# Eight experts instead of six run through three sets of weight slots, and the sets' order changes

## The chip, the cores and the metric

The kernel runs on one core of one Trainium2 chip. The metric is the time of one execution in microseconds, as the device measures it; several executions are made and their median counts. The profile is taken from one more execution of the same program.

The core has a matrix engine (PE, with its weight loads shown as PEld), three engines for elementwise work (DVE, ACT, POOL), and SP, which here does nothing but issue DMAs. Sixteen DMA engines carry all transfers of the core: the weights that SP asks for, the gathers and scatters that POOL asks for, and the instruction blocks that the engines run from.

## The reference

Two layers are applied to 512 sample tokens and 128 prompt tokens of width 1024. Each layer is a mixer (a recurrence with differential attention in layer 0, a gated DeltaNet with grouped-query attention in layer 1) and then a mixture of 16 experts. The change touches the mixture alone:

```python
def expert_choice_ffn(h, router_w, w1, w3, w2):
    n = B * T
    cap = max(1, EC_CAPACITY_FACTOR * n // N_EXPERTS)      # 64 sample rows, 16 prompt rows
    aff = softmax(xf @ router_w)                           # (n, 16)
    gate, idx = lax.top_k(aff.T, cap)                      # each expert picks its rows
    xe = xf[idx]
    hid = silu(xe @ w1) * (xe @ w3)                        # 1024 -> 512, for each expert
    ye = (hid @ w2) * gate                                 # 512 -> 1024
    out = zeros.at[idx].add(ye)
```

All of it is float32. Each expert has three weight matrices of 2 MB (w1, w3, w2), so a layer reads 16 x 3 of them, 48 loads and 100.7 MB, and uses each once.

## The kernel before

**Slots and sets.** Weights wait in nine slots of 2 MB: slots 0 to 2 are the `ring` tensor, slots 3 to 8 lie in the `arena` tensor. For the experts, three slots make a set, one slot each for w1, w3 and w2: set 0 is the first arena set (slots 3, 4, 5), set 1 the second arena set (6, 7, 8), set 2 the ring (0, 2, 1). `FIRST` names the set of each of the first experts, `TURN` the two sets that the rest alternate between; `set_of(e)` gives the set of expert e. Before the change the first six experts use sets 0, 2, 1, 0, 2, 1, and experts 6 to 15 use sets 2, 1, 2, 1 and so on. Set 0 is not used after expert 3.

**SP.** One stream of loads, in program order (`load_stream`, L1811, and `experts_stream`, L1871). `load_expert` (L1847) first waits until the expert that used the slot last has been computed from it (for w1 until its w1 matmuls are done, for w3 its w3 matmuls, for w2 its w2 matmuls), then issues the DMA at L1860. Because SP issues in order, a load that waits holds back every load behind it. With three sets in turn the slot's last user is the expert three places earlier; with two sets it is the expert two places earlier. At the start of a layer's mixture the order is: expert 0 (set 0), two matrices into set 1, three into the ring, then slot 8, the third matrix of set 1, which has to wait for rows that pass through the same bytes (`load_behind_rows`, L1862), then expert 3 and on.

**PE.** `moe_pe` (L1612) runs the experts one behind the other. As the trace counts them, an expert is 128 + 128 matmuls with w1 and w3 (L1648), eight transposes of the next expert's gathered rows (L1631), 16 matmuls of w2 for the sample rows (L1660) and 32 for the prompt rows (L1665); listings of the built program show half as many at L1648, L1660 and L1665. PE waits for each matrix to land. The first `len(FIRST)` experts are written out one by one, then a hardware loop (L1674) runs over pairs of experts, and the last two experts are written out again:

```python
            for e in range(len(FIRST)):
                expert(*by_itself(e), by_itself(e + 1))
            with pe.Fori(0, TURNS - 1) as r:
                expert(*in_loop(r, 0), in_loop(r, 1))
                expert(*in_loop(r, 1), in_loop(r + 1, 0))
            expert(*by_itself(NE - 2), by_itself(NE - 1))
            expert(*by_itself(NE - 1), None)
```

ACT and DVE follow the same division (`moe_act_run` L1682, `moe_dve` L1715), and SP has its own loop at L1888; its loads of the first loop turn are written out (L1884) because their distance to the slot's last user can differ. `TURNS` is half of the experts that are not in `FIRST`: 5, so PE's loop runs four turns, over experts 6 to 13.

**POOL** gathers each expert's rows three experts ahead into `xe[set]` and adds its result rows to HBM from `ye[set]` (`moe_pool`, L1760). After layer 0's last scatter ACT reads the summed rows back (`gather_sum_act`, L1894), and layer 1 begins; its first weight chunks go into the ring as soon as the ring's last expert is done with it (L1818).

Of the kernel before, what the change touches and what calls it, by code (L numbers as in the profile page):

```python
# [34 lines left out]
NE, CAPS, CAPP = 16, 64, 16  # L35
# [43 lines left out]
def build(nc, io, outs):  # L79
    with ExitStack() as ctx:  # L80
# [5 lines left out]
        def S(name):  # L86
            if name not in sems:
                sems[name] = ctx.enter_context(nc.semaphore("s_" + name))
            return sems[name]

        PSUM = ctx.enter_context(nc.psum_tensor("pairs", [P, 4, 1024], F32))
        pair_full = [S(f"pair_full{i}") for i in range(4)]
# [87 lines left out]
        def filled(eng, name):  # L180
            pair, n = units.of[name]
            eng.wait_ge(pair_full[pair], n)
            return PSUM[:, pair, :]
# [56 lines left out]
        first_slots = [0, 1, 2, 0, 1, 2, 0, 2, 1, 2, 2, 0, 2, 2, 2, 1, 2, 2, 2, 0, 1, 2, 6, 7, 0, 2, 1]  # L240

        SETS = ((3, 4, 5), (6, 7, 8), (0, 2, 1))
        FIRST, TURN = (0, 2, 1, 0, 2, 1), (2, 1)
        set_of = lambda e: FIRST[e] if e < len(FIRST) else TURN[(e - len(FIRST)) % 2]

        before = lambda e: sum(set_of(x) == set_of(e) for x in range(e))
# [8 lines left out]
        def by_itself(e):  # L255
            return e, set_of(e), before(e)
# [20 lines left out]
        def chunk_src(c):  # L277
            kind, l, a, b = c
            if kind == "mod":
                return io["w_mod"][l][:, 1024 * a + 512 * b:1024 * a + 512 * b + 512], 512  # L280
            if kind == "in":
                w = io["w_in_ab" if l == 0 else "w_in_cd"][0]
                n = min(512, w.shape[1] - 512 * a)
                return w[:, 512 * a:512 * a + n], n
            return io["w_out"][l][:, 512 * a:512 * a + 512], 512

        def chunk(c):

            n = chunk_src(c)[1]
            return slots[slot_of[c][0]][:, 0:KD * n].rearrange("p (k n) -> p k n", n=n)  # L290
# [13 lines left out]
        moe_base = {}  # L304
# [15 lines left out]
        def setup_late_dma(act):  # L320
            q = S("late_here")
            act.dma_start(rope[:, :, :], io["rope"].rearrange("(t p) n -> p t n", p=P)).then_inc(q, 16)
            for i, j, c in ((2, 5, 0), (3, 4, 0), (2, 4, CK), (3, 5, CK)):
                act.dma_start(cst[c:c + CK, i, :], io["consts"][j, c:c + CK, :]).then_inc(q, 16)
            act.dma_start(cst[:, 4, :], io["consts"][6]).then_inc(q, 16)
            act.dma_start(dk_c[:, :], io["cache_diff_k"][0, 0].rearrange("t h c d -> t (h c d)")).then_inc(q, 16)
            act.dma_start(dv_c[:, :], io["cache_diff_v"][0, 0].rearrange("t h d -> t (h d)")).then_inc(q, 16)
            act.wait_ge(S("wr_zero"), 1)
            for l in range(2):
                act.dma_start(wr[:, l, :, 0:NE], io["router_w"][l].rearrange("(k p) e -> p k e", p=P)).then_inc(q, 16)  # L330
# [4 lines left out]
        def setup_gates_dma(act):  # L335
            q = S("late_here")
            for r in range(2):
                for i, w in enumerate(("lru_wa", "lru_wi")):
                    for half in range(2):
                        src = io[w][0, r].rearrange("(t h) c d -> h c t d", h=2)[half]  # L340
                        act.dma_start(wg[64 * half:64 * half + 64, 2 * r + i, :, 64 * half:64 * half + 64],
                                      src).then_inc(q, 16)
# [3 lines left out]
        def layer1_consts_dma(sp):  # L346
            q = S("consts_here")
            sp.dma_start(rope, io["rope"].rearrange("(t p) n -> p t n", p=P)).then_inc(q, 16)
            for c, parts in ((0, ((0, 0, 1), (1, 2, 4), (3, 7, 19))),
                             (CK, ((0, 0, 1), (1, 3, 4), (2, 2, 3), (3, 13, 19), (9, 7, 13)))):  # L350
                for i, a, b in parts:
                    sp.dma_start(cst64[c:c + CK, i:i + b - a, :],
                                 io["consts"][a:b, c:c + CK, c:c + CK].rearrange("n p m -> p n m")).then_inc(q, 16)
            sp.dma_start(sdel, io["state_delta"][0, 0].rearrange("r h k v -> k (r h) v")).then_inc(q, 16)
# [1247 lines left out]
        PER = (1, 1, 2, 2)  # L1602
# [204 lines left out]
        def read_by_now(sp, c):  # L1807
            u = chunk_last[c]
            (b_filled if u[0] == "late" else filled)(sp, u)

        def load_stream(sp):  # L1811
            for c, s, prev in loads:
                if c[0] != "experts":
                    if prev is not None:
                        if prev[0] == "experts":
                            l = prev[1]
                            pair = 1 + SETS[2].index(s)
                            sp.wait_ge(pair_full[pair], moe_base[l][pair] + (NE - 1) * PER[pair])  # L1818
                        else:
                            read_by_now(sp, prev)  # L1820
                    if c == chunks[0][1]:
                        sp.wait_ge(S("x_here"), 16 * NT)
                    if c == chunks[1][1]:
                        sp.wait_ge(S("m_quarter3"), 16)
                    src, n = chunk_src(c)
                    sp.dma_start(chunk(c), src.rearrange("(k p) n -> p k n", p=P)).then_inc(w_here[s], 16)
                    if c == chunks[1][2]:
                        layer1_consts_dma(sp)
                    if c == ins[0][0]:
                        setup_late_dma(sp)  # L1830
                        sp.wait_ge(S("zeroed"), 2)
                        setup_gates_dma(sp)
                    if c == wouts[c[1]][1]:

                        filled(sp, ("dyT", ST) if c[1] == 0 else ("cyT", 3))
                        sp.wait_ge(S("caches"), (48, 96)[c[1]])
                    if c in (all_mods[16], wouts[1][1]):
                        l = 0 if c == all_mods[16] else 1
                        for j in range(3):
                            load_expert(sp, l, by_itself(0), j, False)  # L1840
                        if l == 1:
                            for j in range(2):
                                load_expert(sp, 1, by_itself(2), j, False)
                else:
                    experts_stream(sp, c[1], prev)

        def load_expert(sp, l, at, j, wait):  # L1847

            base = moe_base[l]
            i, p, _ = at  # L1850
            s = SETS[p][j]
            if wait:
                pair = 1 + j
                sp.wait_ge(pair_full[pair], i * PER[pair] + (base[pair] + (1 - wait) * PER[pair]))
            w = (W1, W3, W2)[j][l]
            if j == 2:
                dst, src = slots[s].rearrange("p (k n) -> p k n", n=D), w[:, bass.ds(i * FT, FT), :]
            else:
                dst, src = slots[s].unsqueeze(1), w[:, bass.ds(i, 1), :]
            sp.dma_start(dst, src).then_inc(w_here[s], 16)  # L1860

        def load_behind_rows(sp, l):  # L1862
            if l == 0:
                for t in range(2, NT):
                    row_landed(sp, 0, t)
            else:
                for p in range(3):
                    sp.wait_ge(S(f"out_room{p}"), 16)
            load_expert(sp, l, by_itself(2), 2, False)

        def experts_stream(sp, l, prev):  # L1871
            if l == 0:
                for j in range(2):
                    read_by_now(sp, prev[SETS[1][j]])
                    load_expert(sp, 0, by_itself(2), j, False)
            for j in sorted(range(3), key=lambda j: chunks[l].index(prev[SETS[2][j]])):
                read_by_now(sp, prev[SETS[2][j]])
                load_expert(sp, l, by_itself(1), j, False)
            load_behind_rows(sp, l)
            for e in range(3, len(FIRST)):  # L1880
                for j in range(3):
                    load_expert(sp, l, by_itself(e), j, 3)
            n = len(FIRST)
            for q in range(2):  # L1884
                back = n + q - max(x for x in range(n + q) if set_of(x) == set_of(n + q))
                for j in range(3):
                    load_expert(sp, l, in_loop(0, q), j, back)
            with sp.Fori(1, TURNS) as r:  # L1888
                for q in range(2):
                    for j in range(3):  # L1890
                        load_expert(sp, l, in_loop(r, q), j, 2)
# [1220 lines left out]
```

## Time and profile before

| what | us |
|---|---|
| median of 3 runs (1717.93 to 1721.51) | 1719.07 |
| the profiled execution | 1721.0 |
| its span, first to last instruction | 1719.2 |
| PE busy | 1564.9 (91%) |
| DVE busy | 667.8 (39%) |
| ACT busy | 427.0 (25%) |
| POOL busy | 253.6 (15%) |

The DMAs moved 325.53 MB, 189 GB/s over the whole span; in the two stretches of the span in which the experts run (about 495 to 770 us and 1436 to 1705 us) it is 350 GB/s and more. The expert weights are 96 loads of 2048 KB, issued at one line. PE is busy nearly everywhere, but the page says itself that a busy PE is not PE at its peak, so what bounds a stretch has to be read from the waits in that stretch. In the listings of instructions in order of time a row has its start, its length, the engine, the line, the operation, the tiles and the count; a bracket behind it gives the idle time of the engine before the row and what ended it, and "issue" there means that PE waited for nothing that the profile names.

### The profile page before, as it was taken

Reading aid. Unit: us, or ns where it says so; the run is one execution under the profiler, and the core shown is the slowest. Engines: PE = TensorE matmul, PEld = TensorE weight load, DVE = VectorE, ACT = ScalarE, POOL = GpSimd, SP = SyncE. Lnnn points to the kernel's source line nnn. Section 1 sums busy time; section 2 is a strip of 40 time slices with the busy share of each in tenths; the row PEclk is TensorE's granted clock in tenths of the full one; section 3 lists DMA queues with packets and bytes.
Section 4 is the critical chain, followed back from the end, with each engine's and each line's share of the span. In section 5 each row is a group of like instructions: output and inputs, shape, how many; then the busy total and the mean of one; then the engine's idle time right before and its main releaser. Section 6 shows DMA issues by size and latency. Waiting matters only on the chain.

```text
span 1719.2 us, 40115 instructions
## 1 busy us (share of the span) xinstructions
PE 1564.9 (91%) x17826; PEld 1030.3 (60%) x17826; DVE 667.8 (39%) x1414; ACT 427.0 (25%) x734; POOL 253.6 (15%) x263
## 2 busy tenths in 40 slices
PE   5999989989979999889999989888888998999995
PEld 2554435655546777656555558666666556676764
DVE  3543584651431111113029736634454143222221
ACT  3245413540411111113010236442232032000000
POOL 0000000000001111100000026154452002121221
PEclk9999999999989999997999999999899999999998
DMA  9535444034599899985112100011112627999995
GB/s 344 179 139 184 159 153 105 1 121 173 207 364 343 291 371 381 378 316 173 49 63 84 52 1 2 1 42 62 51 51 102 254 84 275 376 322 380 378 382 182
DMA packets 89922, 325.53 MB, mean 189 GB/s; under 512 B 11556, under 2 KB 17304, under 8 KB 81592
## 3 DMA queue, kind: packets, MB, share of 16 engines
q1 hardware_dynamic: 75824, 284.80, 43.9%
q0 software_dynamic: 9648, 32.65, 6.9%
q10 hardware_dynamic: 4312, 6.03, 1.0%
q8 instruction: 112, 1.84, 0.4%
q14 instruction: 26, 0.21, 0.0%
HBM read 301.30 MB, written 22.16 MB: 188 GB/s over the span
## 4 chain that ended last, share of the span: by engine, by line
PE 64%; DMA 9%; DVE 7%; issue 3%; ACT 2%; POOL 0%; POOLq 0%; DVEq 0%; SPq 0%; ACTq 0%
PE pairs L225 19%; PE pairs L1648 11%; PE pairs L1660 6%; DMA arena<-in_exp_w 5%; DMA ring<-in_exp_w 3%; PE pairs L1665 3%; PE pairs L371 2%; PE pairs L1264 2%; PE pairs L1631 1%; PE pairs L1278 1%; PE pairs L2209 1%; PE pairs L2189 1%; PE pairs L2172 1%; PE pairs L2415 1%; PE pairs L1925 1%
## 5 line engine op out<-in xcount | busy, mean ns | idle before, releaser
L225 PE MATMUL pairs<-hT,ring 128*128 128x128 f32 (+1 forms) x1120 | 306.0, 435 | 2.2 <-ACT hT L385 2.2
L225 PEld LDWEIGHTS pairs<-hT,ring 128*128 128x128 f32 x1120 | 170.3, 192 | 138.4 <-issue 138.3
L385 ACT ACTIVATE arena<-pairs 128x512 f32<-128x512 f32 (+6 forms) x214 | 124.6, 598 | 372.0 <-PE pairs L225 126.1
L1648 PE MATMUL pairs<-arena 128*64 128x80 f32 x4608 | 169.6, 235 | 14.9 <-issue 8.7
L1648 PEld LDWEIGHTS pairs<-arena 128*64 128x64 f32 x4608 | 164.8, 139 | 24.1 <-issue 20.4
L225 PE MATMUL pairs<-ring,hT 128*128 128x512 f32 (+1 forms) x448 | 178.4, 557 | 0.0
L225 PEld LDWEIGHTS pairs<-ring,hT 128*128 128x128 f32 x448 | 84.3, 190 | 90.1 <-issue 87.1
L1648 PE MATMUL pairs<-arena,ring 128*64 128x80 f32 x3584 | 129.0, 233 | 5.5 <-issue 3.3
L1648 PEld LDWEIGHTS pairs<-arena,ring 128*64 128x64 f32 x3584 | 125.5, 137 | 12.8 <-issue 12.6
L1723 DVE TENSOR_TENSOR arena<-arena,pairs 128x160 f32<-128x160 f32 x64 | 20.6, 322 | 255.3 <-PE pairs L1648 255.3
L385 DVE COPY arena<-pairs 128x512 f32<-128x512 f32 (+7 forms) x37 | 25.2, 703 | 125.3 <-PE pairs L225 120.4
L1351 DVE SCALAR_TENSOR_TENSOR xT<-pairs,modt,xT 128x512 f32<-128x512 f32 x24 | 18.0, 750 | 142.3 <-PE pairs L225 124.5
L1660 PE MATMUL pairs<-arena 128*64 128x512 f32 x288 | 67.5, 611 | 6.3 <-DMA arena<-in_exp_w 6.3
L1693 ACT ACTIVATE arena<-pairs 128x320 f32<-128x320 f32 x32 | 14.0, 438 | 229.9 <-PE pairs L1648 229.9
L1688 ACT ACTIVATE arena<-pairs 128x640 f32<-128x640 f32 x32 | 22.5, 704 | 193.3 <-PE pairs L1631 193.3
L676 ACT ACTIVATE arena<-xT 128x640 f32<-128x640 f32 x32 | 23.3, 736 | 158.0 <-DVE xT L1354 138.6
L371 PE MATMUL pairs<-cst 128*128 128x512 f32 x110 | 56.9, 660 | 3.1 <-DVE hT L1744 2.2
L2138 POOL TENSOR_TENSOR arena<-arena,sm 128x640 f32<-128x640 f32 (+1 forms) x40 | 43.1, 1082 | 89.2 <-DVE sm L2105 89.2
L2841 POOL TENSOR_TENSOR arena<-ring,arena 128x256 f32<-128x256 f32 x60 | 44.0, 750 | 80.0 <-DVE ring L2736 51.9
L1660 PE MATMUL pairs<-ring,arena 128*64 128x512 f32 x224 | 53.5, 621 | 1.6 <-DMA ring<-in_exp_w 1.5
L1772 POOL DMA_INDIRECT hT<-h_rows,arena x32 | 29.6, 924 | 163.6 <-PE pairs L1631 127.9
L493 PE MATMUL pairs<-ring,csil 128*32 128x512 f32 x288 | 40.8, 688 | 11.0 <-DVE modt L593 6.7
(410 smaller groups left out, 2210.8 us busy)
## 6 DMA issues: line engine op xcount, KB each, us to landing
arena<-in_exp_w SPq DMA_DIRECT2D x54, 2048.0 KB, 18.9
ring<-in_exp_w SPq DMA_DIRECT2D x42, 2048.0 KB, 17.4
ring<-in_w_mod SPq DMA_DIRECT2D x22, 2048.0 KB, 8.1
ring<-in_w_in_ab SPq DMA_DIRECT2D x5, 2048.0 KB, 13.4
ring<-in_w_in_cd SPq DMA_DIRECT2D x5, 2048.0 KB, 7.9
ring<-in_w_out SPq DMA_DIRECT2D x4, 2048.0 KB, 10.9
h_rows<-arena POOLq DMA_DIRECT2D x10, 512.0 KB, 3.7
arena<-in_w_mod SPq DMA_DIRECT2D x2, 2048.0 KB, 10.4
```

What stands on the lines that cost most here:

```text
L225: last = pe.matmul(out, lhs(k), rhs(k), start=(k == 0), stop=(k == KD - 1))
L371: pe.matmul(ps[:, 0:512], ident, cst[:, 0:4, :].rearrange("p a b -> p (a b)"), start=True, stop=True)
L385: return eng.activation(dst, src, ACT.Copy) if eng is nc.scalar else eng.tensor_copy(dst, src)
L493: last = pe.matmul(ps[32 * q:32 * q + 32, 0:512], csil[:, k, :], w[:, k, :], start=(j == 0), stop=(j == 1))
L676: act.activation(sq_all[:, k, :] if (l, n) == (1, 0) else sq[:, k % 2, :], xT[:, k, :], ACT.Square).then_inc(S("sq"), 1)
L1264: pe.matmul(ps[:, 0:512], q, k[:, 0:512], start=True, stop=True)
L1648: last = pe.matmul(lin_of(j, f)[c:c + 64, :], w[:, k, f * P + c:f * P + c + 64], rhs, start=(k == 0), stop=(k == KD - 1))
L1660: last = pe.matmul(y_sample[h], hid[:, f, 0:CAPS], w2[:, f, 512 * h:512 * h + 512], start=(f == 0), stop=(f == FT - 1))
L1665: last = pe.matmul(y_prompt[q], hid[:, f, CAPS:CAP], w2[:, f, 256 * q:256 * q + 256], start=(f == 0), stop=(f == FT - 1))
L1772: g.indirect_dma_start(xe[p], None, DR["h", l], off(e)).then_inc(S(f"gathered{p}"), 16)
L2138: g.tensor_tensor(p, p, rsum(j, e).broadcast_to((P, n)), ALU.mult).then_inc(S("g_norm"), 1)
L2841: g.tensor_tensor(am64(j), a64(j), over_heads(C64[f"level{e}{s}"]), ALU.mult).then_inc(S(f"dl_am{e}"), 1)
```

## The change

`FIRST` becomes 0, 1, 2, 0, 1, 2, 0, 1 and `TURN` becomes 2, 0. Eight experts instead of six go through the three sets in turn, and the loop then alternates between the ring and the first arena set; set 1 is not used after expert 7. The sets come in the order first arena, second arena, ring. The other lines of the diff follow from this: expert 1 and expert 2 exchange their sets, so the calls that load them name the expert by its set, and the wait of the next layer's first chunks is written for the ring's last expert (14 before and after).

```diff
-        FIRST, TURN = (0, 2, 1, 0, 2, 1), (2, 1)
+        FIRST, TURN = (0, 1, 2, 0, 1, 2, 0, 1), (2, 0)
...
-                            sp.wait_ge(pair_full[pair], moe_base[l][pair] + (NE - 1) * PER[pair])
+                            last = max(e for e in range(NE) if set_of(e) == 2)
+                            sp.wait_ge(pair_full[pair], moe_base[l][pair] + (last + 1) * PER[pair])
...
-                                load_expert(sp, 1, by_itself(2), j, False)
+                                load_expert(sp, 1, by_itself(FIRST.index(1)), j, False)
...
-            load_expert(sp, l, by_itself(2), 2, False)
+            load_expert(sp, l, by_itself(FIRST.index(1)), 2, False)
...
-                    load_expert(sp, 0, by_itself(2), j, False)
+                    load_expert(sp, 0, by_itself(FIRST.index(1)), j, False)
...
-                load_expert(sp, l, by_itself(1), j, False)
+                load_expert(sp, l, by_itself(FIRST.index(2)), j, False)
```

On SP, in layer 0, this is what stands from the third matrix of set 1 to SP's loop before the change (a row with x2 is w1 and w3 of an expert, the row of form 128x4x1024 behind it its w2; `arena` and `ring` tell the set):

```order
L1860 DMA arena<-in_exp_w 128x4x1024
L1860 DMA arena<-in_exp_w 128x4096 x2
L1860 DMA arena<-in_exp_w 128x4x1024
L1860 DMA ring<-in_exp_w 128x4096 x2
L1860 DMA ring<-in_exp_w 128x4x1024
L1860 DMA arena<-in_exp_w 128x4096 x2
L1860 DMA arena<-in_exp_w 128x4x1024
L1860 DMA ring<-in_exp_w 128x4096 x2
L1860 DMA ring<-in_exp_w 128x4x1024
L1860 DMA arena<-in_exp_w 128x4096 x2
L1860 DMA arena<-in_exp_w 128x4x1024
L1888 UNCONDITIONAL_BRANCH
```

These are slot 8 and then experts 3 to 7; experts 6 and 7, the last two, go to the sets of experts 4 and 5. On SP after the change, from expert 6 to the loop:

```order
L1861 DMA arena<-in_exp_w 128x4096 x2
L1861 DMA arena<-in_exp_w 128x4x1024
L1861 DMA arena<-in_exp_w 128x4096 x2
L1861 DMA arena<-in_exp_w 128x4x1024
L1861 DMA ring<-in_exp_w 128x4096 x2
L1861 DMA ring<-in_exp_w 128x4x1024
L1861 DMA arena<-in_exp_w 128x4096 x2
L1861 DMA arena<-in_exp_w 128x4x1024
L1889 UNCONDITIONAL_BRANCH
```

Experts 6 to 9 now stand here: 6 goes to the set of expert 3, 7 to that of 4, 8 to that of 5 and 9 to that of 6; the loop begins with expert 10, which goes to the set of expert 8.

On PE, in layer 0, at the end of the written-out experts (L1648 is w1 and w3, L1631 the next expert's transposes, L1660 and L1665 w2):

```order
@@ -307,4 +311,8 @@
 L1660 MATMUL pairs<-ring,arena 64x512 x8
 L1665 MATMUL pairs<-ring,arena 16x256 x16
+L1648 MATMUL pairs<-arena 64x80 x128
+L1631 MATMUL pairs<-cst,hT 128x80 x8
+L1660 MATMUL pairs<-arena 64x512 x8
+L1665 MATMUL pairs<-arena 16x256 x16
 L1648 MATMUL pairs<-arena 64x80 x128
 L1631 MATMUL pairs<-cst,hT 128x80 x8
```

A written-out expert has been added here, and another earlier in the sequence; the loop behind them keeps its two experts and runs three turns instead of four. The matmuls of an expert are the same.

## Rows read from the trace of the kernel before

**Rows 1.** Windows: stretch, PE, PEld, DVE, ACT, POOL busy, PEclk, DMA share, GB/s.
```profile
562.00:574.00 12.00, 12.00 (x213) 8.08 (x211) 2.25 (x5) 2.24 (x4) 2.33 (x2) 1.00 0.40 116
584.00:763.00 179.00, 167.18 (x3394) 127.95 (x3384) 28.27 (x66) 25.78 (x42) 22.93 (x19) 1.00 1.02 379
```

**Rows 2.** SP in order of time, 553 to 574 and 1488 to 1510: start, length.
```profile
553.47 0.38 SPq L1860 DMA_DIRECT2D arena<-in_exp_w  x1
573.83 0.33 SPq L1860 DMA_DIRECT2D ring<-in_exp_w  x1
...
1488.11 0.38 SPq L1860 DMA_DIRECT2D arena<-in_exp_w  x1
1509.04 0.33 SPq L1860 DMA_DIRECT2D ring<-in_exp_w  x1
```

**Rows 3.** DMA issues of the same four moments: KB, us from issue to landing.
```profile
arena<-in_exp_w SPq DMA_DIRECT2D x1, 2048.0 KB, 16.0
ring<-in_exp_w SPq DMA_DIRECT2D x1, 2048.0 KB, 9.5
...
arena<-in_exp_w SPq DMA_DIRECT2D x1, 2048.0 KB, 19.5
ring<-in_exp_w SPq DMA_DIRECT2D x1, 2048.0 KB, 10.6
```

**Rows 4.** PE in order of time, layer 0, experts 4 to 8.
```profile
569.14 9.07 PE L1648 MATMUL pairs<-arena,ring 128*64 128x80 f32 x256
...
584.62 5.54 PE L1648 MATMUL pairs<-arena 128*64 128x80 f32 x153
...
600.55 7.89 PE L1648 MATMUL pairs<-arena,ring 128*64 128x80 f32 x221
...
617.09 5.75 PE L1648 MATMUL pairs<-arena 128*64 128x80 f32 x160
624.62 3.54 PE L1648 MATMUL pairs<-arena 128*64 128x80 f32 x96 [1.77 <-issue]
...
634.57 5.62 PE L1648 MATMUL pairs<-arena,ring 128*64 128x80 f32 x156
```

**Rows 5.** PE in order of time, layer 0, expert 10 and the end.
```profile
665.53 9.07 PE L1648 MATMUL pairs<-arena,ring 128*64 128x80 f32 x256
...
742.99 1.19 PE L1648 MATMUL pairs<-arena,ring 128*64 128x80 f32 x28 [0.71 <-issue]
...
762.64 5.30 PE L1660 MATMUL pairs<-arena 128*64 128x512 f32 x16 [2.22 <-DMA arena<-in_exp_w]
767.87 1.92 PE L1665 MATMUL pairs<-arena 128*16 128x256 f32 x32
```

**Rows 6.** PE in order of time, layer 1, experts 4 to 8.
```profile
1504.35 9.07 PE L1648 MATMUL pairs<-arena,ring 128*64 128x80 f32 x256
...
1519.83 4.51 PE L1648 MATMUL pairs<-arena 128*64 128x80 f32 x124
...
1538.54 6.86 PE L1648 MATMUL pairs<-arena,ring 128*64 128x80 f32 x191
...
1555.39 4.78 PE L1648 MATMUL pairs<-arena 128*64 128x80 f32 x131
...
1574.04 2.16 PE L1648 MATMUL pairs<-arena,ring 128*64 128x80 f32 x56
```

**Rows 7.** PE in order of time, layer 1, expert 10 and the end.
```profile
1605.01 1.19 PE L1648 MATMUL pairs<-arena,ring 128*64 128x80 f32 x28
...
1699.45 3.65 PE L1660 MATMUL pairs<-arena 128*64 128x512 f32 x16 [1.74 <-DMA arena<-in_exp_w]
1703.03 1.92 PE L1665 MATMUL pairs<-arena 128*16 128x256 f32 x32
```

**Rows 8.** DMA queues from 565 to 636, then 565 to 738: packets, MB, share.
```profile
q8 instruction: 11, 0.18, 1.0%
...
q8 instruction: 11, 0.18, 0.4%
```

## The prediction, made before the changed kernel was run

> **What bounds the kernel now.** I read the two expert stretches and nothing else, because the change moves nothing outside them. First the windows: the DMA engines' share of busy time. From 584 to 763 us in layer 0 it is 1.02, 379 GB/s, with PE waiting only in part of that time; from 562 to 574 us it is 0.40 [rows 1]. So the loads run at the engines' full rate, but for one hole. Then SP's listing and the landing times say what the hole is. In layer 0 the w2 of expert 5 is issued at 553.47 and lands 16.0 us later, at 569.5; the next load, w1 of expert 6, is issued at 573.83 and lands 9.5 us later, at 583.3 [rows 2, 3]. It was held until the w1 matmuls of expert 4 were done, which began at 569.14 [rows 4], since expert 6 is the first that shares its set with the expert two places ahead. Layer 1 has the same hole: landings at 1488.11 + 19.5 = 1507.6 and 1509.04 + 10.6 = 1519.6 [rows 2, 3], expert 4 starting at 1504.35 [rows 6].
>
> Then the ends. In both layers PE's last wait is for the last w2: 2.22 us until 762.64 in layer 0, 1.74 us until 1699.45 in layer 1 [rows 5, 7]. Each layer's experts therefore end when the stream of loads ends, plus what PE does with the last matrix (to 767.87 + 1.92 = 769.8 and to 1703.03 + 1.92 = 1704.95). From the first load behind the hole to the last there are 29 intervals: (762.6 - 583.3) / 29 and (1699.4 - 1519.6) / 29, both 6.2 us a load.
>
> PE is close behind. An expert with no wait takes 15.48 us (584.62 - 569.14, and 1519.83 - 1504.35) [rows 4, 6], and three loads take 18.6. PE starts with full sets and so falls on the stream only at the end: from expert 10 on six experts would take 92.9 us, and take 104.3 (769.8 - 665.53) and 99.9 (1704.95 - 1605.01) [rows 5, 7]. What PE can give back by faster data is at most 11.4 and 7.0 us.
>
> **A second limit on PE.** In the experts written out and in the first turn of the loop, PE stops for "issue". The starts of experts 5, 6, 7 and 8 in layer 0 are 15.93, 16.54 and 17.48 apart, with one stop of 1.77 us at 624.62 [rows 4]: 0.45, 1.06 and 2.00 more than 15.48, 1.17 in the mean. In layer 1 they are 18.71, 16.85 and 18.65 apart [rows 6]: 3.23, 1.37 and 3.17 more, 2.59 in the mean. Experts 8 and 9 together, in the loop's second turn, take 30.96 and 30.97 us (665.53 - 634.57, 1605.01 - 1574.04) [rows 4 to 7], twice 15.48: no stop at all. The instruction queue says why I think it is code that PE waits for: 11 blocks of 16 KB from 565 to 636 us, and still 11 from 565 to 738 [rows 8]. Blocks arrive for written-out experts and the loop's first turn, and none for its repeats. Every block shares the sixteen engines with the weights.
>
> **The change part by part.** Removed: the wait of experts 6, 7, 8 and 9 for the expert two places ahead; they wait for three places ahead. In layer 0, w1 of expert 6 then waits for expert 3, done before 569.14, so it can be queued before expert 5's w2 has landed. It lands one interval after it, 569.5 + 6.2 = 575.7 instead of 583.3: 7.6 us. In layer 1 it is 1519.6 - 1507.6 - 6.2 = 5.8 us. The stream has no other hole, so its end moves by the same: PE would end at 762.2 and 1699.1 if data alone bound it.
>
> Moved: the start of two-set turns, to expert 10, whose w1 waits for expert 8's w1 matmuls. In layer 0 expert 9's w2 lands at 569.5 + 12 x 6.2 = 643.9, and expert 8's w1 is done a quarter of an expert or so behind 634.57, with what is added below about 641: released before the stream runs dry, no new hole. In layer 1 the landing is at 1582.0 and expert 8's w1 done at about 1574.04 + 4.65 + 2.6 = 1581.3 (4.65 us is half of the 9.07 row, with its delay); landing 10.6 us later it is 3.7 us behind the stream's 1588.2. That leaves 1702.8 for the data in layer 1 at worst, and it does not decide (below).
>
> Added: experts 6 and 7 stand written out, 8 and 9 become the loop's first turn, and two experts fewer run in repeats. So 8 and 9, which had no stop, now fetch code beside a full stream. No row shows these two so; their price lies between 0 (experts 4 in both layers, written out, 15.48) and 3.2 each (the worst above). I take the mean of experts 5 to 7 of the same layer, which are nearest in place and in load: 2.3 us for the two in layer 0, 5.2 in layer 1. In layer 0 the hole lay over experts 4 and 5 and kept the engines free; with data in its place I give these two the mean as well, 2 x 1.17 - 0.45 = 1.9 more. PE's own end is then 665.5 + 2.3 + 1.9 + 92.9 + 1.0 (stops of the two last, written-out experts, 0.71 of it at 742.99 [rows 5]) = 763.6 in layer 0, and 1605.0 + 5.2 + 92.9 + 0.2 = 1703.3 in layer 1.
>
> Exchanged: experts 1 and 2 swap sets. SP's issues keep their order and waits up to expert 5; what differs is that expert 1's w2 is now the load behind the rows. It is still issued before expert 3's loads, which wait for expert 0's matmuls, and expert 1 reads its w2 a whole expert later; cover of more than 10 us, cost nothing. If the cover failed PE would stop once, by the few us that are short. POOL's gathers and ACT's and DVE's loops follow the sets; a gather's buffer is free earlier. The ring's last expert is 14 as before, so layer 1's first chunks go out at the same place.
>
> The sum: the later of the two ends counts. Layer 0: 763.6 against 769.8, 6.2 us less. Layer 1: 1703.3 against 1704.95, 1.6 us less. Together 7.8, taken as 8. What follows each end (reading the sums back; the last scatter) starts from it and moves with it. The profiled execution would go from 1721.0 to 1713; it is 1.9 over the median of the runs, 1719.07, and from that I predict **1711 us**.
>
> **Rivals.** (1) Code costs nothing: PE's blocks come in time once the stream is smooth. Then the data's ends hold: 7.6 + 5.8 = 13.4 us less, 1705.7. For it: expert 4 had no stop in either layer. Against it: six of six experts 5 to 7 had one. The Trainium skill ("Runtime: NRT & Kernel Launch", section Instruction fetch mechanics) states this rival as a rule: crossing a 16 KiB block is mostly hidden, a branch out of the window is what stalls, and full unrolling is preferred. By that rule written-out experts cost no more than looped ones and the time would be 1705.7; the trace has the stops in the written-out code and none in the repeats, so I give it little.
>
> (2) Code eats the gain: at 2.3 us for each of experts 4 to 9 in layer 0 ((769.8 - 1.0 - 92.9 - 662.0) / 6, 662.0 being 665.5 without its 3.5 us of stops) and 2.4 in layer 1 the ends stay where they are: 1719. Layer 1's mean of 2.59 is already there, layer 0's is half of it.
>
> (3) Slower: PE becomes the bound from expert 4 to the end, because blocks that compete with a stream without holes come later than they did. It decides from the 2.3 and 2.4 us just worked out. At 3.2 us each, the worst seen, layer 0 ends at 662.0 + 6 x 3.2 + 92.9 + 1.0 = 775.1 and layer 1 at 1597.2 + 19.2 + 92.9 + 0.2 = 1709.5: 9.9 us more, 1729.
>
> (4) The change doesn't do what it says: the hole only moves to expert 10, and the stream ends where it did, 1719. It needs expert 8 to be done some 6 us later than worked out, which is PE behind by as much.
>
> **How the numbers follow.** The forecast has 0.55, rival 1 0.17, rival 2 0.16, rival 3 0.07, rival 4 0.05. A measurement of this kernel can tell about 0.2%, 3.4 us, from no change. The forecast reaches from 1707 to 1716 (layer 1's code at 0 to 2.59 us, layer 0's at 0.6 to 1.7), nearly all of it faster; with rival 1 that is 0.72 faster, 0.21 the same (rivals 2 and 4), 0.07 slower. The range goes from 1704, below rival 1, up to 1719, which holds half of rivals 2 and 4.
>
> **What would show it.** Right: no low slice in the DMA share between experts 5 and 6; the w1 of expert 6 issued before expert 5's w2 lands; more "issue" stops in experts 6 to 9 of each layer, some 1 us an expert in layer 0 and 2 to 3 in layer 1; waits for weights from expert 11 on that are shorter or gone; four experts' more instruction blocks in all, about 10 of 16 KB. Wrong: a new low slice at expert 10; experts 8 and 9 at 15.48 us (rival 1); starts of experts 4 to 9 more than 17.8 us apart (rivals 2 and 3); a stop of expert 1 at its w2.

## The result and the profile after

The changed kernel takes 1702.7 us in the median of four runs (1700.49 to 1709.0), beside 1718.5 for the kernel before: ratio 0.9909, 95% interval 0.9887 to 0.9931. That is 15.8 us less, twice the 7.8 of the sum and 1.3 us below the range's low end. Nine later runs of the same kernel give 1705.6 (1698.39 to 1715.98), ratio 0.9927 (0.9902 to 0.9952), 12 to 14 us less.

The profiled execution took 1709.0 us, the slowest of its four, with a span of 1707.2. SP in order of time, as in [rows 2] (start, length):

```profile
551.62 0.38 SPq L1861 DMA_DIRECT2D ring<-in_exp_w  x1
556.18 0.33 SPq L1861 DMA_DIRECT2D arena<-in_exp_w  x1
```

The DMA issue of the first of these, with the time to its landing at the end, as in [rows 3]:

```profile
ring<-in_exp_w SPq DMA_DIRECT2D x1, 2048.0 KB, 16.3
```

The windows, as in [rows 1] (stretch, PE, PEld, DVE, ACT, POOL busy, PE's clock, DMA share, GB/s), three of layer 0 and one of layer 1:

```profile
562.00:574.00 12.00, 12.00 (x250) 8.73 (x248) 1.98 (x5) 2.15 (x4) 2.34 (x2) 1.00 1.03 407
584.00:640.00 56.00, 52.57 (x1093) 40.92 (x1089) 9.37 (x22) 7.96 (x13) 8.43 (x7) 1.00 1.02 372
640.00:650.00 10.00, 9.31 (x146) 6.06 (x145) 0.64 (x2) 1.39 (x2) 0.91 (x1) 1.00 0.98 356
...
1501.00:1510.00 9.00, 8.47 (x238) 8.22 (x236) 2.25 (x5) 0.44 (x1) 3.65 (x3) 1.00 1.00 394
```

Layer 1's hole in the kernel before, for the last of these:

```profile
1502.00:1510.00 8.00, 8.00 (x198) 6.49 (x196) 3.42 (x6) 0.44 (x1) 2.72 (x2) 1.00 0.55 160
```

Expert 5's w2 is issued at 551.62 and lands 16.3 us later, at 567.9; expert 6's w1 is issued at 556.18, long before that, where it was issued 4.3 us after it. The stretch that held the hole has a DMA share of 1.03 instead of 0.40 [rows 1], in layer 1 it is 1.00 instead of 0.55, and no new hole stands before expert 10 (0.98 from 640 to 650).

PE in layer 0, experts 4 to 10 and the end, as in [rows 4, 5] (start, length, line, count of matmuls, in brackets the idle time before the row and its cause):

```profile
566.97 7.55 PE L1648 MATMUL pairs<-arena 128*64 128x80 f32 x211
575.38 1.81 PE L1648 MATMUL pairs<-arena 128*64 128x80 f32 x45 [0.86 <-issue]
...
583.59 5.54 PE L1648 MATMUL pairs<-arena,ring 128*64 128x80 f32 x153
...
609.67 1.39 PE L1648 MATMUL pairs<-arena 128*64 128x80 f32 x33 [1.49 <-issue]
...
624.60 3.40 PE L1648 MATMUL pairs<-arena 128*64 128x80 f32 x91 [1.18 <-issue]
...
634.41 8.31 PE L1648 MATMUL pairs<-arena,ring 128*64 128x80 f32 x233
643.41 1.05 PE L1648 MATMUL pairs<-arena,ring 128*64 128x80 f32 x23 [0.69 <-issue]
...
650.86 6.17 PE L1648 MATMUL pairs<-arena 128*64 128x80 f32 x172
657.56 3.12 PE L1648 MATMUL pairs<-arena 128*64 128x80 f32 x84 [0.53 <-issue]
...
667.09 1.12 PE L1648 MATMUL pairs<-arena,ring 128*64 128x80 f32 x26
...
758.21 1.92 PE L1665 MATMUL pairs<-arena 128*16 128x256 f32 x32
```

PE in layer 1, where experts 4 and 10 begin and expert 15 ends:

```profile
1501.09 6.99 PE L1648 MATMUL pairs<-arena 128*64 128x80 f32 x194
...
1599.84 0.36 PE L1648 MATMUL pairs<-arena,ring 128*64 128x80 f32 x4
...
1691.04 1.92 PE L1665 MATMUL pairs<-arena 128*16 128x256 f32 x32
```

All that PE waits for in layer 0 from 560 to 761 us, and then in layer 1 from 1500 to 1694 us (line, cause: us in total, times, longest):

```profile
PE pairs L1648 <- issue: 6.2, 8, 1.5
...
PE pairs L1648 <- issue: 3.6, 5, 0.9
PE pairs L1631 <- issue: 1.5, 1, 1.5
```

No row for a weight is left. Expert 10 begins at 667.09 and expert 15 ends at 760.13, 93.0 us for six experts against 104.3. In layer 1 expert 4 begins at 1501.09, expert 10 at 1599.84, and the end is at 1692.96. The profile's instruction queue shows 122 blocks instead of 112.

Lengths of the stretches, from the starts of experts 0, 4 and 10 and the end of 15 in the listings in order of time:

| us | layer 0: 0 to 3 | 4 to 9 | 10 to 15 | layer 1: 0 to 3 | 4 to 9 | 10 to 15 |
|---|---|---|---|---|---|---|
| before | 72.1 | 96.4 | 104.3 | 64.6 | 100.7 | 99.9 |
| after | 66.8 | 100.1 | 93.0 | 68.1 | 98.8 | 93.1 |
| after, second profile | 70.0 | 98.8 | 92.9 | 67.1 | 99.5 | 93.3 |

The stretches are 18.0 us shorter in the first profile after, 16.3 in the second. The first shows only 12.0 less in the span because it gives back 3.1 us ahead of layer 0's experts and 3.0 between the layers; there, from 996 to 1006 us, the granted clock was at 0.50, where the profile before has 1.00.

### The profile page after: what moved, and what is told of

Same layout as the page of the kernel before. It is cut to its first block, busy times and chain, and to the rows that moved or that the text cites. A ratio compares the mean times of both kernels' runs of the same rounds, so it can differ in the third digit from the quotient of the medians.

```text
span 1707.2 us, 39998 instructions
## 1 busy us (share of the span) xinstructions
PE 1571.3 (92%) x17826; PEld 1034.9 (61%) x17826; DVE 667.8 (39%) x1414; ACT 426.9 (25%) x734; POOL 253.5 (15%) x263
## 4 chain that ended last, share of the span: by engine, by line
PE 73%; DVE 7%; issue 3%; ACT 1%; DMA 1%; POOL 0%; POOLq 0%; DVEq 0%; ACTq 0%
PE pairs L225 19%; PE pairs L1648 17%; PE pairs L1660 7%; PE pairs L1665 3%; PE pairs L1631 2%; PE pairs L371 2%; PE pairs L1264 2%; PE pairs L2416 1%; PE pairs L2210 1%; PE pairs L2190 1%; PE pairs L1278 1%; PE pairs L2173 1%; PE pairs L1926 1%; PE pairs L762 1%; PE pairs L2427 1%
## 5 line engine op out<-in xcount | busy, mean ns | idle before, releaser
L1648 PE MATMUL pairs<-arena 128*64 128x80 f32 x5120 | 186.8, 235 | 9.7 <-issue 8.0
L1648 PEld LDWEIGHTS pairs<-arena 128*64 128x64 f32 x5120 | 181.7, 138 | 19.7 <-issue 17.2
L1648 PE MATMUL pairs<-arena,ring 128*64 128x80 f32 x3072 | 111.0, 233 | 5.8 <-issue 5.8
L1648 PEld LDWEIGHTS pairs<-arena,ring 128*64 128x64 f32 x3072 | 107.9, 137 | 12.1 <-issue 12.1
L1660 PE MATMUL pairs<-arena 128*64 128x512 f32 x320 | 74.8, 610 | 0.0
L1688 ACT ACTIVATE arena<-pairs 128x640 f32<-128x640 f32 x32 | 22.5, 704 | 193.1 <-PE pairs L1631 193.1
L371 PE MATMUL pairs<-cst 128*128 128x512 f32 x110 | 60.8, 698 | 3.2 <-DVE hT L1744 2.3
L1587 POOL DMA_DIRECT2D h_rows<-arena x10 | 5.4, 538 | 295.7 <-ACT arena L385 295.7
## 6 DMA issues: line engine op xcount, KB each, us to landing
arena<-in_exp_w SPq DMA_DIRECT2D x60, 2048.0 KB, 18.8
ring<-in_exp_w SPq DMA_DIRECT2D x36, 2048.0 KB, 18.7
```

Source lines behind the costliest of these rows:

```text
L371: pe.matmul(ps[:, 0:512], ident, cst[:, 0:4, :].rearrange("p a b -> p (a b)"), start=True, stop=True)
L1648: last = pe.matmul(lin_of(j, f)[c:c + 64, :], w[:, k, f * P + c:f * P + c + 64], rhs, start=(k == 0), stop=(k == KD - 1))
L1660: last = pe.matmul(y_sample[h], hid[:, f, 0:CAPS], w2[:, f, 512 * h:512 * h + 512], start=(f == 0), stop=(f == FT - 1))
```

## The experiments

**The added code without the third set.** The sets stay as they were before the change, and eight experts are written out; expert 6 waits for expert 4 again.

```diff
-        FIRST, TURN = (0, 1, 2, 0, 1, 2, 0, 1), (2, 0)
+        FIRST, TURN = (0, 2, 1, 0, 2, 1, 2, 1), (2, 1)
...
-                    load_expert(sp, l, by_itself(e), j, 3)
+                    load_expert(sp, l, by_itself(e), j, e - max(x for x in range(e) if set_of(x) == set_of(e)))
```

The second pair of lines makes each load wait for the slot's last user, however far back it is; the four other kernels below that change only `FIRST` and `TURN` have it too, shown there as "...".

> Eight experts are written out as in the changed kernel, but with the sets of the kernel before (0, 2, 1, 0, 2, 1, 2, 1, then 2, 1 in turn), so expert 6 still waits for the expert two places ahead. It separates the cost of the added code from the gain of the third set. Theory A (blocks of code that come late cost PE 1 to 2.6 us for each added written-out expert): experts 8 and 9, which took 15.48 us each before, take 1 to 2.6 us more each in both layers, but the loads still end where they ended, so PE only waits less for them at the end, and the time stays within 2 us of the kernel before, 1717 to 1721. Theory B (code comes in time, it costs nothing): experts 8 and 9 stay at 15.48 us and the time is that of the kernel before, 1718.5. Theory C (the gain comes from writing the code out and not from the sets): the time falls to about 1703.

Measured: 1721.0, ratio 1.0003 (0.9985 to 1.0022). The hole is there (0.42 from 562 to 574). Experts 8 and 9 of layer 0 in order of time, with their new stops:

```profile
643.99 1.05 PE L1648 MATMUL pairs<-arena,ring 128*64 128x80 f32 x23 [1.32 <-issue]
...
658.69 3.13 PE L1648 MATMUL pairs<-arena 128*64 128x80 f32 x84 [1.07 <-issue]
```

They take 17.1 and 16.8 us in layer 0, 16.6 and 17.3 in layer 1, where they took 15.48 each. The code costs 1.1 to 1.8 us an expert, and as long as the loads bound the end, it doesn't show in the time: theory A. The gain is not the code's, so it is the sets'.

**The order of the sets alone.** Six experts, new order.

```diff
-        FIRST, TURN = (0, 1, 2, 0, 1, 2, 0, 1), (2, 0)
+        FIRST, TURN = (0, 1, 2, 0, 1, 2), (1, 2)
...
```

> The new order of the sets alone: 0, 1, 2, 0, 1, 2 written out, then 1 and 2 in turn, so six experts in three sets as before, with experts 1 and 2 in each other's set. Experts 0 to 3 of layer 0 took 72.1 us in the profile before and 66.8 in the one after. Theory A (that is the clock: the granted clock was 0.50 from 527 to 534 us before and not after, and it comes and goes with the execution): the time is that of the kernel before, 1717 to 1720, and the hole in the stream behind expert 5 is there. Theory B (the exchange of the sets makes the first experts faster): 3 to 5 us less, about 1714.

Measured: 1719.95, ratio 1.0009 (0.9988 to 1.003): theory A. The profiled execution, 1714.34 us, was the fastest of its ten; it has 66.5 us for experts 0 to 3 of layer 0, as after the change, but the median shows no time gained. Part of what these four take goes with the clock: before, the granted clock from 528 to 533 us was 0.50 and expert 1's w2 took 5.97 us; after, 1.00 and 3.65. The second profile of the changed kernel has the low clock there for a part (0.71 in the mean) and 70.0 us. The clock is not all of it. Leaving out the kernels that change the loads or the loop, experts 0 to 3 of layer 0 take 68.3 to 72.1 us in the four profiles with the old order and 66.4 to 70.0 in the six with the new one, and PE's stop in expert 1 is 2.0 to 3.2 us in the four and 1.2 to 2.2 in the six. So a gain of some us in these four experts from the new order is not excluded.

**The changed kernel again.**

> The changed kernel once more, for a second profile and more times. If the granted clock of one execution made the differences outside the experts 4 to 15, then experts 4 to 9 again take 0.8 to 1.5 us over 15.48 in the mean, PE again waits for no weights from expert 4 on, and experts 0 to 3 of layer 0 lie anywhere between 66 and 73 us with the low clock in them or not. If experts 0 to 3 are faster by the change itself, they take 66 to 68 us again. Time 1700 to 1705.

Measured: 1705.6, 0.6 us above the band. Experts 4 to 9 take 98.8 and 99.5 us, 1.0 and 1.1 each over 15.48; between 565 and 760 us PE's waits are 5.0 us of issue stops and nothing else (in layer 1 one wait of 0.3 us for a w2 is left); experts 0 to 3 of layer 0 lie between the two earlier profiles. That goes with the clock, as far as one more profile can say.

**Eight experts in the old order.**

```diff
-        FIRST, TURN = (0, 1, 2, 0, 1, 2, 0, 1), (2, 0)
+        FIRST, TURN = (0, 2, 1, 0, 2, 1, 0, 2), (1, 0)
...
```

> Eight experts in three sets in the old order: 0, 2, 1, 0, 2, 1, 0, 2, then 1 and 0 in turn; the ring is free after expert 7. Theory A (the order of the sets does nothing, the third set for experts 6 to 9 does it all): the time of the changed kernel within 3 us, 1700 to 1706. Theory B (the new order gives 3 to 5 us of the gain): 1706 to 1709.

Measured: 1707.4, ratio 0.9947 (0.9924 to 0.9969). The interval overlaps that of the changed kernel, and the sixteen experts take 261.1 and 260.7 us (261.8 and 259.9 in the second profile after). By the median it lies in theory B's band, by the profile it is theory A's; the two ratios with their intervals leave the order anything from a loss of 2 us to a gain of 9, so the times alone don't settle it; the sixteen experts of a layer differ by 1.1 us at most from the changed kernel's two profiles. Most of the gain, 1707.4 against 1717.5 for the kernel before in the same series, comes without the new order.

**The engines nearly idle.** The weights of experts 3 to 15 are left out but for 64 columns of each row, the code is the same.

```diff
+            if wait:
+                dst, src = dst[:, :, 0:64], src[:, :, 0:64]
             sp.dma_start(dst, src).then_inc(w_here[s], 16)
```

> The changed kernel with the weights of experts 3 to 15 left out but for a strip of 64 columns of each row, so the DMA engines are nearly idle while the same code runs. Theory A (PE's issue stops are blocks of code that come late because the engines are full of weights): the stops of the written-out experts 4 to 9 are gone, each takes 15.48 us, and layer 1's sixteen experts take 248 to 250 us instead of 260; the time is about 1680. Theory B (a block of code costs PE the same whatever the engines do): the stops stay, about 1.1 us an expert, 1700.

Measured: 1677.7, in one run. The instruction queue over layer 0's experts (packets, MB, share) in this kernel, 500 to 748 us:

```profile
q8 instruction: 30, 0.49, 0.8%
```

The same in the changed kernel, 498 to 761 us:

```profile
q8 instruction: 30, 0.49, 0.7%
```

And the window from 530 to 690 us of this kernel, in which the DMA share is 0.29 instead of about 1.0:

```profile
530.00:690.00 160.00, 160.00 (x3258) 121.96 (x3248) 27.62 (x64) 26.19 (x42) 24.48 (x21) 1.00 0.29 55
```

As many blocks of code, 30, and PE is busy for all 160 us: no stop at all, experts 4 to 9 at 15.48 us each in both layers, layer 1's sixteen 246.7 us instead of 260.0. Theory A: here blocks of code are late only beside full DMA engines. The sixteen experts of the changed kernel take 11 us more in layer 0 (260.0 against 249.0) and 13 in layer 1; that is the stops and the lower clock behind some of them.

**More of the same: ten and twelve experts.**

```diff
-        FIRST, TURN = (0, 1, 2, 0, 1, 2, 0, 1), (2, 0)
+        FIRST, TURN = (0, 1, 2, 0, 1, 2, 0, 1, 2, 0), (1, 2)
...
```
```diff
-        FIRST, TURN = (0, 1, 2, 0, 1, 2, 0, 1), (2, 0)
+        FIRST, TURN = (0, 1, 2, 0, 1, 2, 0, 1, 2, 0, 1, 2), (0, 1)
...
```

> Twelve experts go through the three sets in turn, all written out, then loops of two over sets 0 and 1. In the profile after, PE waits for no weights from expert 4 on, and each of the experts 4 to 9 takes 1.1 us more than 15.48. Theory A (PE and its late code are now the bound): four more experts with late code in each layer cost 4.4 us a layer, no load is waited for, and the time is 7 to 10 us over the changed kernel's, about 1711. Theory B (the loads still bound, by the pause of the stream before expert 10): the pause is gone and the time falls by 2 to 6 us, about 1699.

> Ten experts go through the three sets and are written out, then loops of two over sets 1 and 2; it lies between the changed kernel, about 1705, and the twelve, 1720. Theory A (each written-out expert costs PE 1 to 2 us once no load is waited for): 1708 to 1714, no waits for weights. Theory B (twelve was slow for another reason, the clock or the ring's later release): 1703 to 1706.

Measured: twelve 1720.45 (ratio 1.0007, 0.998 to 1.0035), ten 1720.44 (1.0009, 0.9989 to 1.0029). Both give the whole gain back, and no load is waited for in either: theory A in kind, and more than either expected. Expert 10 of layer 0 in the ten, where it is the loop's first turn (in the changed kernel it is in the loop's second turn and took 15.5 us):

```profile
666.33 4.37 PE L1648 MATMUL pairs<-arena 128*64 128x80 f32 x118
672.50 4.64 PE L1648 MATMUL pairs<-arena 128*64 128x80 f32 x127 [1.81 <-issue]
678.80 0.63 PE L1648 MATMUL pairs<-arena 128*64 128x80 f32 x11 [1.66 <-issue]
```

Two stops in one expert, 127 matmuls apart, and 19.5 us. Twelve has such pairs at experts 10 and 12 (18.6 and 18.1 us). Their experts 0 to 15 sum to 529.7 and 534.8 us over both layers, against 521.7 in the changed kernel's second profile: 8 and 13 us more. The profiled execution of the twelve is 15.8 us over that of the changed kernel, so 13 of them are found there; that of the ten was one of its fastest, 1714.75, and is 9.0 over, so where its median loses 6 us more is not shown.

**A loop of three.** If repeats fetch nothing, a loop over all three sets would need no written-out experts and no pause.

```diff
-            for e in range(len(FIRST)):
-                expert(*by_itself(e), by_itself(e + 1))
-            with pe.Fori(0, TURNS - 1) as r:
-                expert(*in_loop(r, 0), in_loop(r, 1))
-                expert(*in_loop(r, 1), in_loop(r + 1, 0))
-            expert(*by_itself(NE - 2), by_itself(NE - 1))
+            with pe.Fori(0, TURNS) as r:
+                expert(*in_loop(r, 0), in_loop(r, 1))
+                expert(*in_loop(r, 1), in_loop(r, 2))
+                expert(*in_loop(r, 2), in_loop(r + 1, 0))
             expert(*by_itself(NE - 1), None)
...
```

The lines left out do the same for the loops of ACT and DVE and write SP's loads out.

> All sixteen experts go through the three sets in turn, and PE runs experts 0 to 14 in a loop of three experts a turn, five turns, with expert 15 alone behind it; SP's loads are written out. Theory A (late code is the bound, and repeats of a loop fetch none): from expert 3 to 14 there are no issue stops, the stream has no pause, each layer ends when the loads end, 2 to 5 us earlier than in the changed kernel: 1693 to 1699. If a body of three experts does not stay in PE's instruction memory, every turn fetches, all experts have late code, and the time is 5 to 14 us over the changed kernel's: 1708 to 1717.

Measured: 1792.1, ratio 1.0427 (1.0376 to 1.0478), worse than the bad case of the expectation. The instruction queue from 498 to 813 us, layer 0's experts:

```profile
q8 instruction: 46, 0.75, 0.9%
```

PE's waits in the same stretch, the longest row:

```profile
PE pairs L1647 <- issue: 41.1, 18, 5.4
```

46 blocks where the changed kernel has 30: every turn fetches its code again. The sixteen experts take 313.9 us; beside the stops, the granted clock is 0.91 in the mean of this stretch, 0.99 in the changed kernel's. The Trainium skill ("Runtime: NRT & Kernel Launch", section Instruction fetch mechanics) gives PE's instruction memory as 2,048 instructions. A body of three experts would be about 1,880 by this trace (312 matmuls with as many weight loads an expert, and a few of the sequencer's), less than that, and it did not stay; a body of two, about 1,250, does. And a stop reaches 5.4 us, where no written-out expert had more than 3.24.

**Where the edges of the blocks fall.** In layer 1 before, expert 5's first row has 124 matmuls [rows 6]; the rows behind it in that listing:

```profile
1525.46 4.64 PE L1648 MATMUL pairs<-arena 128*64 128x80 f32 x127 [1.12 <-issue]
1531.77 0.37 PE L1648 MATMUL pairs<-arena 128*64 128x80 f32 x5 [1.67 <-issue]
```

It stops after 124 matmuls and again 127 later. 128 matmuls and their 128 weight loads make 256 instructions, and four more written-out experts of 624 of them draw ten more blocks (122 against 112), 2.5 each, where 624 / 256 is 2.4; so I read these as block edges (a record or two is missing). That a stop ends with the arrival of a block is in the trace too. The instruction queue from 1522.8 to 1523.8 and from 1529.3 to 1530.3 us:

```profile
q8 instruction: 1, 0.02, 7.2%
...
q8 instruction: 1, 0.02, 5.5%
```

These packets end at 1524.05 and 1530.37, and the stops end 1.4 us behind each. In the sixteen experts of both layers in the profile before and in the two after, all 43 issue stops of 0.4 us or more end 1.2 to 1.6 us behind the end of such a packet.

Experts 5 and 7 had two such stops each, all others of that stretch one or none. Two kernels move the edges in layer 1: the kernel before with twelve small matmuls ahead of the first expert, and the changed kernel with 54 in place of three wide ones.

```diff
             keep_busy(pe, PSUM[:, 0, :], 3)
+            for _ in range(12 if l == 1 else 0):
+                pe.matmul(PSUM[:, 0, 0:8], ident, cst[:, 0, 0:8], start=True, stop=True)
```
```diff
-            keep_busy(pe, PSUM[:, 0, :], 3)
+            if l == 0:
+                keep_busy(pe, PSUM[:, 0, :], 3)
+            for _ in range(54 if l == 1 else 0):
+                pe.matmul(PSUM[:, 0, 0:32], ident, cst[:, 0, 0:32], start=True, stop=True)
```

> The kernel before, with twelve matmuls of 8 columns put in front of layer 1's first expert, which moves the edges of the 16 KB blocks of code against the experts by 48 instructions and changes nothing else. Before, experts 5 and 7 of layer 1 took 18.7 us each with two stops, at their 248th and 503rd and at their 263rd and 519th instruction, expert 6 took 16.8 with one. Theory A (a block costs by where its edge falls in an expert; two edges in the w1 and w3 matmuls, one near the beginning, cost twice): the edges move to about 200 and 455, and 215 and 471, and experts 5 and 7 take 16 to 17 us. Theory B (it is the place behind the hole, or the loop's first turn): they stay at 18 to 19 us. The time is that of the kernel before in both, since the loads bound it, 1716 to 1721.

> The changed kernel, with the three wide matmuls that keep the engine busy before layer 1's first expert replaced by 54 of 32 columns: 204 instructions more in front of the experts, which puts no edge of a code block within 20 instructions of an expert's beginning or of its 256th. In the changed kernel experts 3 and 5 of layer 1 have such edges and took 18.8 to 19.0 and 16.8 to 17.3 us. Theory A (the edge's place sets the price): expert 3 takes 16 to 17 us, layer 1's experts 257 to 259 us instead of 260, and the time is 0 to 3 us below the changed kernel's, which can hardly be told. Theory B (the place in the stream sets it): expert 3 stays at 18.8 us and the time is the same or 1 to 2 us more for the added matmuls.

Measured: 1723.6 (ratio 1.0022, 1.0004 to 1.0039) and 1725.3 (1.0038, 1.0022 to 1.0053), both above the bands expected. In the shifted kernel before, experts 5 and 7 of layer 1:

```profile
1527.28 8.10 PE L1648 MATMUL pairs<-arena 128*64 128x80 f32 x227
1535.96 1.20 PE L1648 MATMUL pairs<-arena 128*64 128x80 f32 x29 [0.58 <-issue]
...
1543.57 6.03 PE L1648 MATMUL pairs<-arena,ring 128*64 128x80 f32 x167
...
1560.52 8.38 PE L1648 MATMUL pairs<-arena 128*64 128x80 f32 x235
1569.49 0.97 PE L1648 MATMUL pairs<-arena 128*64 128x80 f32 x21 [0.59 <-issue]
```

One stop each and 16.3 us (1543.57 - 1527.28) and 16.4, where they had 18.7; the hole and the loop's first turn stand where they stood. Theory A, as to the place; two edges still lie in each of these experts' w1 and w3 matmuls (by their count, 99 and 227 matmuls into expert 5), but only the later one stops PE. Experts 4 to 9 take 96.0 us instead of 100.7, and the time doesn't fall, since the loads bind (the kernel lost some of it at the start: expert 0 took 18.4 us).

Two kernels from above rule out that this is one profile's chance. The six experts in the new order have the code of the kernel before at the same places; their layer 1 has expert 5's stops after 124 and 127 matmuls again:

```profile
1518.31 4.64 PE L1648 MATMUL pairs<-arena,ring 128*64 128x80 f32 x127 [1.42 <-issue]
1524.34 0.37 PE L1648 MATMUL pairs<-arena,ring 128*64 128x80 f32 x5 [1.39 <-issue]
```

Experts 5 and 7 take 18.7 and 19.0 us there. The kernel with the added code but without the third set has the loads and the hole of the kernel before and the code places of the changed one; its experts 5 and 7 take 17.2 and 16.8.

In the shifted changed kernel expert 3 falls from 18.8 to 16.4 us, as theory A has it, but expert 6 rises to 18.7 with two stops, so the layer gains nothing (262.4 us); and its edges, 104 and 232 matmuls in, lie where others cost less. The place is thus not the whole of it. The time itself says nothing on the edges: the small matmuls took 20 us, at half clock, which the expectation had at 1 to 2. Their row in order of time:

```profile
1429.29 20.03 PE L1673 MATMUL pairs<-cst 128*128 128x32 f32 x108
```

And a window of them, with the clock in the third place from the end:

```profile
1433.00:1450.00 17.00, 17.00 (x84) 17.00 (x84) 0.00 (x0) 0.00 (x0) 0.00 (x0) 0.50 0.49 191
```

## Why the prediction was right and wrong

**The hole: right.** It is gone in both layers, and eight experts written out without the third set gain nothing (1721.0). Nothing new stands before expert 10.

**The end: right in kind and size.** PE was forecast to be the later of the two ends, and from expert 4 on it waits for no weight. Experts 10 to 15 were to take 93.9 and 93.1 us and take 93.0 and 93.1: 11.2 and 6.8 us less. In layer 0 the last w2 is issued at 729.30 and lands 22.8 us later, at 752.1; PE comes for it at 754.6. The loads are only 2.5 us ahead, which is also about all that better code could still give there. In layer 1 the last w2 is issued at 1662.06 and lands 23.2 us later, 2.2 us before PE comes for it at 1687.44. The landings of these two loads:

```profile
arena<-in_exp_w SPq DMA_DIRECT2D x1, 2048.0 KB, 22.8
...
arena<-in_exp_w SPq DMA_DIRECT2D x1, 2048.0 KB, 23.2
```

The data's term was sized well: from the landing of expert 5's w2 to the last landing it takes 184.2 and 184.3 us, where 185.5 and 186.0 were forecast and 193.1 and 191.8 were there before.

**The price of the code: right in layer 0, wrong in layer 1.** Layer 0: 92.9 us plus 7.7 were forecast for experts 4 to 9, 100.6; measured 100.1 and 98.8. Layer 1: 92.9 plus 7.8 plus 5.2, 105.9; measured 98.8 and 99.5. This is the step that failed: the 2.59 us, the mean of experts 5, 6 and 7 in layer 1, taken for experts 8 and 9 and kept for 5 to 7. Two of these three had two block edges at costly places; the shifted kernel took that away and had 16.3 and 16.4 us. The change shifts the edges as well, since it adds code ahead of them, and experts 4 to 9 cost 1.0 to 1.1 us each in the mean of a profile (0.2 to 1.9 singly). The mean was of three that are not alike, and the sum took it as a property of the stage. In layer 0 the change adds no code ahead of experts 5 to 7: they stop after 153, 221 and 160 matmuls before [rows 4] and after 153, 223 and 165 now, so there the mean could be carried over.

The mis-sized price makes 6.4 to 7.1 of the 8 to 10 us by which PE's stretches are shorter than the sum. The sum counts the later of two ends, though. With 1.1 us for each of the six, PE's end in layer 1 is 1597.2 + 6.6 + 92.9 + 0.2 = 1696.9, ahead of the data's 1699.1, so the sum would have been 6.2 + 5.8 = 12.0 and not 7.8. What is left are small terms, among them the 1.3 and 1.7 us by which the loads went faster than forecast, and experts 0 to 3.

**Experts 0 to 3: left out.** They were forecast at no change. In layer 0 they took 5.3 and 2.1 us less in the two profiles; the clock around 530 us is part of that, and whether the order is another stays open. In layer 1 they took 3.5 and 2.5 more: expert 3 takes 18.8 and 19.0 us, with a stop and then a low clock; the shifted changed kernel has 16.4 there. This goes with the places of the code as well: expert 3 of layer 1 takes 18.8 to 19.6 us in all four profiles of unshifted kernels with eight experts written out and full loads, and 16.4 to 16.9 in the three with six. Together the two layers differ from the kernel before by 1.8 us less and 0.4 more.

**The rivals.** Rival 1 (code costs nothing, 1705.7) came closest by its time and is wrong by its reason: in the first profile PE stops for code in eleven of the twelve experts 4 to 9. That its number fits is luck of the sizes: even with these stops PE comes for the last matrix only 2.2 to 2.5 us after it has landed. By the rule of the Trainium skill ("Runtime: NRT & Kernel Launch", section Instruction fetch mechanics) the crossing of a block is mostly hidden; the trace agrees where the DMA share is 0.29 (no stop in experts 4 to 9), and not beside the full stream (1.0 to 1.1 us an expert). Rival 2 (the code eats the gain) is what ten and twelve experts do. Rival 3 needed 2.3 us an expert; ten and twelve come near it only where an expert has two edges. Rival 4 did not happen.

## What to carry to other kernels

Price a stop by what is at its place, not by the mean of its neighbours: here the same code cost 1 or 3 us an expert, in part by where the edges of its blocks fell, and any change of code ahead of it moves them. When a data hole is filled, the next limit is a few microseconds behind, so a small dose (two more experts) gains and a double dose gives it back. Written-out code that runs beside a saturated weight stream was not free here (1.0 to 1.1 us an expert); the repeats of a loop body of two experts were (15.48 us each, no stop).

## What the runs showed of the hardware that was not expected

A body of about 1,250 PE instructions is kept between the turns of a loop and one of about 1,880 is not, and then a turn is dearer than straight code: 41.1 us of issue stops over layer 0's experts, where the changed kernel has 8.7.

108 matmul records of 32 columns, back to back and with PE busy throughout, ran at a granted clock of 0.50 and took 20.03 us, 185 ns each, so they are no cheap padding.

Why two edges in one expert cost more at some places than at others stays open; the shifted changed kernel shows that the place within the expert alone doesn't tell it.
